# Two more products of a gated convolution mixer as split products

### What does this kernel compute?

```python
def mixer_c(h, past_c, w_in, conv_w, w_out):
    z = h @ w_in
    bg, cg, hx = jnp.split(z, 3, axis=-1)
    hc, new_past_c = causal_dwconv(cg * hx, past_c, conv_w)   # 3 taps
    return (bg * hc) @ w_out, new_past_c
```

### What does the change do?

`cg` and `outc` join the split kinds. ACT writes 16 more high slabs and reads 16 more low sums, DVE writes 16 more low slabs; the mixer's blocks get a high half (ACT), a low half (POOL) and a half-precision copy (DVE); the three slabs of the next ConvFFN that were split among the output products are now split in the common order.

```diff
-SPLIT_KINDS = ("up", "down", "hx", "bg")
+SPLIT_KINDS = ("up", "down", "cg", "hx", "bg", "outc")
 # PE
-                product(("cg", c), main(NORM_AT[2]), T - NORM_AT[2],
-                        (lambda k: pe.wait_ge(xg_ready, KD * 2 + k + 1)) if c == 0 else None)
-                split_product(("hx", c), x_split, x16, *(x_there(2) if c == 0 else ()))
+                split_product(("cg", c), x_split, x16, *(x_there(2) if c == 0 else ()))
+                split_product(("hx", c), x_split, x16)
...
-                product(("outc", m), lambda k: hv[:, k, NORM_AT[3]:T], T - NORM_AT[3],
-                        (lambda k: pe.wait_ge(result_ready, UNIT_C + k + 1)) if m == 0 else None)
+                split_product(("outc", m), hidden, hidden16,
+                              *((lambda k: pe.wait_ge(mixed_lo, k + 1), lambda k: pe.wait_ge(mixed16_ready, k + 1))
+                                if m == 0 else ()))
 # ACT
+            def mixed_high(c):
+                act.wait_ge(result_ready, UNIT_C + c + 1)
+                own = slice(begin("outc", 0), T)
+                nc.scalar.activation(hidden[:, c, 0, own], hv[:, c, own], ACT.Copy).then_inc(mixed_hi, 1)
...
             for c in range(KD):
+                split_highs("cg", c)
+                read_low("cg", c)
                 split_highs("hx", c)
                 read_low("hx", c)
                 split_highs("bg", c)
                 tap0(UNIT_C + c, cst("conv_c_w", 3 * c), begin("bg", c))
                 read_low("bg", c)
+                if c:
+                    mixed_high(c - 1)
+            mixed_high(KD - 1)
 # POOL
+            def mixed_low(c):
+                pool.wait_ge(result_ready, UNIT_C + c + 1)
+                pool.wait_ge(mixed_hi, c + 1)
+                own = slice(begin("outc", 0), T)
+                nc.gpsimd.tensor_tensor(hidden[:, c, 1, own], hv[:, c, own], hidden[:, c, 0, own].bitcast(F32),
+                                        ALU.subtract).then_inc(mixed_lo, 1)
...
 # DVE
+            def mixed_half(c):
+                dve.wait_ge(result_ready, UNIT_C + c + 1)
+                own = slice(begin("outc", 0), T)
+                half(hidden16[:, c, own], hv[:, c, own]).then_inc(mixed16_ready, 1)
...
             for c in range(KD):
                 q = UNIT_C + c
                 unit_free(q)
-                scaled(c_gate[:, q % DEPTH3, :], "cg", c)
+                scaled_split(c_gate[:, q % DEPTH3, :], "cg", c)
+                if c:
+                    split_lows("cg", c)
                 scaled_split(c_val[:, q % DEPTH3, :], "hx", c)
                 split_lows("hx", c)
                 dve.wait_ge(cin_ready, c + 1)
                 gap3(q, cst("state_c", 2 * c, 2))
                 split_lows("bg", c)
-                taps_and_factor(q, lambda k: cst("conv_c_w", 3 * c + k), 1.0, "bg", c)
-            plain_residuals(3, "outc")
+                taps_and_factor(q, lambda k: cst("conv_c_w", 3 * c + k), H_SCALE, "bg", c)
+                if c:
+                    mixed_half(c - 1)
+            split_residuals(3, "outc")
```

More of the change, by code:

```diff
@@ L346, in build @@
         hid16_ready = sem("hid16_ready")
+        mixed_hi = sem("mixed_hi")
+        mixed_lo = sem("mixed_lo")
+        mixed16_ready = sem("mixed16_ready")
         x_hi = sem("x_hi")
@@ L702, in next_norm @@
                     if m < KD and key[0] in SPLIT_KINDS:
-                        if m == 0:
+                        if m == 0 and key[0] == "down":
                             hidden_high(key[1], FF - 1)
@@ L706, in next_norm @@
                         read_low(*key, m, scale=SUM_SCALE)
-                    if norm == 3 and m in FIRST_SPLITS:
-                        split_high(first_highs(1)[FIRST_SPLITS.index(m)])
                     if m == 0:
@@ L726, in ffn @@
             def ffn(l):
-                for s in first_highs(l)[len(FIRST_SPLITS):]:
+                for s in first_highs(l)[0 if l else len(FIRST_SPLITS):]:
                     split_high(s)
@@ L922, in _ @@
                     new_c[:, 4 * c:4 * c + 4].rearrange("p (s n) -> p s n", s=2), begin("bg", c))
+                if c:
+                    mixed_low(c - 1)
+            mixed_low(KD - 1)
             for i in range(DEPTH3):
@@ L1142, in unit_free @@
                     dve.wait_ge(result_ready, q - DEPTH3 + 1)
-            def scaled(out, *key):
-                o = begin(*key)
-                dve.tensor_tensor(out[:, o:T], read(*key)[:, 0:T - o], r[:, o:T], ALU.mult).then_inc(evacuated, 1)
+            def mixed_half(c):
+                dve.wait_ge(result_ready, UNIT_C + c + 1)
+                own = slice(begin("outc", 0), T)
+                half(hidden16[:, c, own], hv[:, c, own]).then_inc(mixed16_ready, 1)
             def split_low(s):
@@ L1179, in scaled_split, with split_residuals @@
                                          ALU.mult).then_inc(evacuated, 1)
-            def down(l):
-                norm = 2 * l + 2
+            def split_residuals(norm, *kind):
                 for m in range(KD):
-                    for s in splits(LOWS_AHEAD, "down", l, m):
+                    for s in splits(LOWS_AHEAD, *kind, m):
                         split_low(s)
[L1187 to L1190, removed]
+                        if kind[0] == "down" and SPLIT_SLABS[s] == FIRST_TILE[*kind, 0] // 8 + LOWS_AHEAD:
+                            hidden_half(kind[1], FF - 1)
+                    if kind[0] == "outc" and m == 0:
+                        mixed_half(KD - 1)
+                    high, low = read_split(*kind, m)
+                    own = x[:, m, frames(begin(*kind, m))]
                     n = step(dve.scalar_tensor_tensor(own, high, SUM_SCALE, own, ALU.mult, ALU.add))
@@ L1213, in ffn @@
                     gap3(q, cst("state_f", 2 * at, 2))
-                    if j:
+                    if j or l:
                         split_lows("up", l, j)
@@ L1218, in ffn @@
                         hidden_half(l, j - 1)
-                down(l)
+                split_residuals(2 * l + 2, "down", l)
             def plain_residuals(norm, kind):
@@ L1227, in plain_residuals @@
                     if m in FIRST_SPLITS:
-                        split_low(splits(LOWS_AHEAD, "up", norm // 2, 0)[FIRST_SPLITS.index(m)])
+                        split_low(splits(LOWS_AHEAD, "up", 0, 0)[FIRST_SPLITS.index(m)])
                 x_half(norm, KD - 1)
@@ L1235, in _ @@
             mean_square("rms2")
+            split_lows("cg", 0)
             norm_rows(2)
```

### What did one profiled run look like?

The page is one execution under the profiler, slowest core; times in us unless marked ns, Lnnn a source line. Parts: engine busy times, 40 slices in busy tenths (PEclk is TensorE's granted clock), DMA queues, the critical chain, the costliest instruction groups (busy, mean ns, idle before and its releaser), DMA issues.

```text
span 421.0 us, 8960 instructions; the slowest of 8 cores (400.9 to 421.0 us)
## 1 busy us (share of the span) xinstructions
PE 394.2 (94%) x3138; PEld 372.7 (89%) x3138; DVE 298.7 (71%) x748; ACT 219.8 (52%) x482; POOL 158.6 (38%) x353
## 2 busy tenths in 40 slices
PE   6999985999999999999999999799999999999980
PEld 5994574999999999989999999799999999989980
DVE  1399999464867677688895887255877677787851
ACT  3324540574654555568885551463655555576720
POOL 1259877053632322341623455243522322330111
PEclk9988875788888888889999999888888888888885
DMA  8999892467898988999999999787877877895004
GB/s 214 337 299 358 294 325 53 129 216 222 246 266 251 274 261 253 272 268 316 332 334 240 304 313 323 197 261 241 297 248 258 293 260 252 273 269 210 1 2 52
DMA packets 30956, 103.27 MB, mean 245 GB/s; under 512 B 4576, under 2 KB 6240, under 8 KB 30816
## 3 DMA queue, kind: packets, MB, share of 16 engines
q1 hardware_dynamic: 28736, 100.56, 77.0%
q10 hardware_dynamic: 2176, 2.15, 2.4%
HBM read 101.85 MB, written 0.84 MB: 244 GB/s over the span
## 4 chain that ended last, share of the span: by engine, by line
PE 74%; DVE 10%; issue 4%; POOL 4%; DMA 3%; ACT 2%; SPq 1%; ACTq 0%; DVEq 0%; POOLq 0%
PE psum L406 34%; PE psum L426 26%; PE psum L435 13%; DVE conv L1002 4%; DMA hv<-xv_in 3%; DVE conv L999 1%; DVE w_lo L1155 1%; POOL conv L815 1%; POOL a_in L826 1%; POOL hidden L889 1%; PE psum L456 1%; SPq L377 1%; DVE v_rows L1068 0%; SPq L366 0%; PE psum L529 0%
## 5 line engine op out<-in xcount | busy, mean ns | idle before, releaser
L406 PE MATMUL psum<-xg,ring 128*128 128x138 f32 (+3 forms) x1024 | 157.0, 315 | 2.4 <-DMA ring<-slabs 1.5
L406 PEld LDWEIGHTS psum<-xg,ring 128*128 128x128 f32 x1024 | 146.4, 216 | 4.7 <-DMA ring<-slabs 2.0
L1155 DVE SCALAR_TENSOR_TENSOR w_lo<-ring,w_hi 128x1024 f16<-128x1024 f32 x104 | 127.5, 1245 | 0.0
L649 ACT ACTIVATE w_hi<-ring 128x1024 fp32r<-128x1024 f32 x104 | 107.5, 1046 | 5.5 <-PE psum L426 3.0
L426 PE MATMUL psum<-x_split,w_hi 128*128 128x272 f32 (+1 forms) x480 | 80.9, 316 | 0.0
L426 PEld LDWEIGHTS psum<-x_split,w_hi 128*128 128x128 f32 x480 | 69.4, 211 | 0.0
L426 PE MATMUL psum<-hidden,w_hi 128*128 128x272 f32 (+1 forms) x352 | 61.7, 316 | 1.8 <-POOL hidden L889 1.8
L879 POOL TENSOR_TENSOR result<-silu,factor 128x104 f32<-128x104 f32 (+1 forms) x44 | 19.1, 435 | 114.0 <-ACT silu L738 105.6
L426 PEld LDWEIGHTS psum<-hidden,w_hi 128*128 128x128 f32 x352 | 51.0, 208 | 2.3 <-POOL hidden L889 2.3
L685 ACT ACTIVATE conv_out<-conv_in,const 128x136 f32<-128x136 f32 (+1 forms) x52 | 21.2, 408 | 46.4 <-DVE conv_in L1107 46.4
L435 PE MATMUL psum<-x,w_lo 128*128 128x136 f16 (+1 forms) x480 | 42.9, 238 | 0.0
(11 more groups left out here) (109 smaller groups left out, 460.4 us busy)
## 6 DMA issues: line engine op xcount, KB each, us to landing
ring<-slabs SPq DMA_DIRECT2D x188, 512.0 KB, 5.8
mix_w<-mix ACTq DMA_DIRECT2D x1, 828.0 KB, 12.6
hv<-xv_in SPq DMA_DIRECT2D x1, 768.0 KB, 11.8
x_all<-x_in SPq DMA_DIRECT2D x4, 168.0 KB, 6.9
y<-xg SPq DMA_DIRECT2D x2, 201.0 KB, 5.5
ln_v_rows<-lnv ACTq DMA_DIRECT2D x1, 384.0 KB, 8.5
bias_s<-bs ACTq DMA_DIRECT2D x1, 276.0 KB, 13.9
const<-consts ACTq DMA_DIRECT2D x1, 258.0 KB, 6.4
```

The source lines that it names most:

```text
L406: last = nc.tensor.matmul(psum[:, bank(*key), 0:n], tile(FIRST_TILE[key] + k), rhs(k), start=k == 0, stop=k == ks - 1)
L649: nc.scalar.activation(w_hi[:, s % SPLIT_DEPTH, :], slab(n), ACT.Copy, scale=W_SCALE).then_inc(w_hi_ready, 1)
L1155: dve.scalar_tensor_tensor(w_lo[:, i, :], slab(SPLIT_SLABS[s]), W_SCALE, w_hi[:, i, :].bitcast(F32), ALU.mult, ALU.subtract).then_inc(w_lo ...
```

### What were the times without the change?

| what | value |
|---|---|
| time, median of 3 | 393.32 us (392.74 to 393.9) |
| profiled execution, span of the slowest core | 421.0 us (cores: 400.9 to 421.0) |
| PE busy | 394.2 us, 94% |
| DVE busy | 298.7 us, 71% |
| ACT busy | 219.8 us, 52% |
| POOL busy | 158.6 us, 38% |
| chain that ended last | PE 74%, DVE 10%, POOL 4%, DMA 3%, ACT 2% |
| granted PE clock, 209 to 261 us / 261.3 to 281.8 us | 1.00 / 0.87 |
| DVE passes on one 128x136 block (L1146, L1176, L1178) | 292, 286, 306 ns |
| ACT read of a low sum (L679) / copy to `x_split` (L720) / square (L722), 209 to 282 us | 277 / 316 / 298 ns |

### Did it help?

Slower: a run takes 5.9% more time than it did.

The change makes the kernel slower: the fastest execution took 415.66 us against 392.66 us, and the ratio of the times is 1.0593 (95% interval 1.0559 to 1.0627), some 23 us.

What follows compares the result with a forecast made beforehand. PE was taken to bound the mixer before, DVE its units after. Units (7 to 11 us), output stage (3), first unit (1 to 2) and outc wait (1) summed to 12 to 17 us; 12 taken gave 405.5 us, range 398 to 411 us.

Steps and rivals of the forecast that it cites:

- the price of the output stage: Output stage: ACT needs 2.3 us per tile against 1.57 us of PE and nearly 2 us per product before; costs about 3 us.
- the growth of the wait before outc: Before the first output product: the 2.55 us wait grows by the high and the low pass, about 1 us.
- the choice of 12 us: Whole kernel: 12 taken from 12 to 17 us slower, since slabs split ahead and a better clocked PE may give some back.
- PE saves 4 to 6 us: Mixer: splitting cg and outc takes some 0.3 us from each of sixteen products, 4 to 6 us of PE time.
- DVE takes over the units at 5.9 to 6.4 us, 7 to 11 us in all: Mixer's units: DVE's work rises from about 4.2 to about 5.9 us, above PE's 4.7 us; eight units get 7 to 11 us longer.
- The first unit costs 1 to 2 us: First unit: PE must wait for low halves that the plain cg used to hide, 1 to 2 us.
- The rival that PE stays the bound and the kernel reaches 388 us: Whole kernel: DVE's extra passes fit into unseen slack and PE's saving arrives, 388 us; faster by over 0.3% had chance 0.08.

### Why was the prediction wrong?

The direction and the main mechanism were right, the size was not: about 12 us were forecast (405.5 us, range to 411 us), and 23 us came (415.7 us against 392.7 us). The main cause is that DVE became the bound of the mixer's eight units (the products cg, hx and bg of one block): a unit went from 4.96 to 6.49 us, 8 x 1.53 = 12.2 of the 22.1 us that were lost between the first cg and the second plain product (gate product) of the next ConvFFN. With the three low passes of a unit on DVE, which write the low parts of the weight slabs, cut to an eighth of their columns (and the low and high passes of the output stage cut too), and all else in the units left, a unit fell to 4.74 us; with one of ACT's three high passes cut instead it stayed at 6.49 us.

The steps that failed are the price of the output stage, the growth of the wait before outc, and the choice of 12 us, the low end of a sum of 12 to 17 us, for a gain that did not come. Against the upper ends, the units with their first wait were 1.2 us short (13 us forecast, 14.2 us measured), the wait before outc 1.4 us (1 and 2.4 us) and the output stage 2.5 us (3 and 5.5 us): 5.1 us in all. Taking 12 instead of 17 cost the other 5 us.

- **PE saves 4 to 6 us.** PE's own pace gives the low end: 4.74 us a unit once DVE is relieved, 0.22 us less than before, and 1.54 us per output product where a plain one took 13.12 us / 7.1 = 1.84 us; eight of each make 4.2 us. In the changed kernel nothing of it reaches the time, since PE waits.
- **DVE takes over the units at 5.9 to 6.4 us, 7 to 11 us in all.** The right engine, a size slightly too small. Its work is 5.98 us, close to the forecast 5.9; of its 0.73 us wait for POOL 0.51 us stayed, so a unit takes 6.49 us and eight cost 12.2 us. The forecast left the size of that wait open. POOL's 128 x 32 pass lasts 1.17 us on the mean beside a low pass of DVE, and 0.26 us where the low passes are short; at 0.26 us, an estimate from these rows, POOL would be done within DVE's low pass of 1.21 us, and DVE would not wait behind it. The Trainium skill, "SBUF — State Buffer", section "SBUF: two separate sides", says that a DVE operation with two SBUF inputs and a GpSimd one that reads SBUF exclude each other for a whole instruction; the trace agrees, POOL's pass ends 0.12 us behind DVE's (244.36 and 244.24 us).
- **The first unit costs 1 to 2 us.** It waited 1.40 us for the low half of `x_split`. The second unit then waited 1.74 us for a low pass of DVE, which the prediction did not have.
- **The wait before outc grows by 1 us.** PE starts the first output product, waits for the last blocks and restarts; that stretch grew by 2.4 us (from 4.05 to 6.48 us). With the low passes of the units and both kinds of pass in the output stage short it was 4.0 us, with one high pass of a unit and the output stage's low passes short 5.6 us. So the growth comes from DVE's low passes and not from the two added copies, which stayed in both; a part of it goes through POOL, whose 128 x 102 pass before the restart lasts 1.39 us beside a low pass and 0.45 us beside a short one.
- **The output stage costs about 3 us, by ACT.** This step failed most among the terms. It counted ACT's 2.3 us per tile (1.96 us in the trace) and stopped at the last outc. The "nearly 2 us" of a plain product that it set against that was 2.2 us in its row (15.86 us for 114 of 128 matmuls, at a granted clock of 0.87), and 1.84 us at full clock. Up to the first gate product the stage lost only 1.4 us. But PE runs ahead to the next ConvFFN and waits for its input there, another 4.1 us: from the restart of outc to the second gate product the changed kernel needs 22.9 us, 17.4 us before, 5.5 us more. DVE stands right behind ACT, which the prediction did not say: with ACT's passes short the stretch took 22.9 us, with DVE's short 21.6 us, with both short (and the units' low passes short) 18.7 us.
- **Slabs split ahead and a better clocked PE in the next ConvFFN give some back, so 12 of 12 to 17 us.** No row carried this, no run shows such a gain, and the clock went the other way. After its 5.49 us wait before outc PE ran 4.6 us at half clock, 1.2 GHz, and another 3.0 us after the waits at the gate product: half of 7.6 us, at most some 3.8 us, is lost there (an estimate; ACT's pace hides a part). Before, PE kept its full clock through its 2.24 us wait. The Trainium skill, "TensorE: Matmul & The Clock Gate", section "Part 1: The HAM clock gate", has an idle PE fall to 1.2 GHz; the trace agrees. The length of a wait alone did not decide: behind the 1.40 us wait at the first cg the changed kernel kept its full clock, and with one low pass of a unit and the output stage's high passes short PE ran 7.0 us at 0.53. Without that deduction, and with the 4.1 us at the ConvFFN's start in the sum, 12 to 17 us would have become 16 to 21 us.

The rival that PE stays the bound and the kernel reaches 388 us found no support. Even with the low passes of the units and both kinds of pass in the output stage short the kernel took 396.3 us, beside 394.1 to 396.5 us of before: PE then still waits 1.40 us at the first cg and 3.0 us before outc, and runs 4.7 us at half clock behind that.

Split alone, cg made the stretch from the first cg to the second gate product 75.8 us and outc 73.7 us (62.0 us before, 84.1 us with both). Either half is a loss.

### What carries over to other kernels?

Before work moves from the bound engine to others, count each engine's instructions over one period of the loop, with the waits that will stay: an engine that is idle for 0.7 us in 5 us cannot take a pass of 1.2 us without stretching the period, whatever its mean share says (DVE: 71%). Follow a stage to the point where the next one has its input, not to its last product, and look for the engine that stands right behind the bound. A deduction for a gain that no row shows has no place in a sum.

### What did the runs show of the hardware?

- A 128 x 32 pass of POOL took 1.17 us on the mean beside DVE's low passes of 1.22 us and 0.26 us beside passes of 0.28 us. The price of a DVE pass with two SBUF inputs includes what it makes POOL wait, and what then waits for POOL.
- In the five kernels with outc split, PE's granted clock was 0.50 behind its wait before outc (3.00 to 5.60 us), and a split tile's high product took 2.14 us there, at full clock 1.25 us. Behind the 2.24 us wait of the kernel before the clock stayed at 1.00. Behind a 1.40 us wait at the first cg it stayed at 1.00 in the changed kernel and fell to 0.53 in the one with one low pass of a unit and the output stage's high passes short: how long PE waits does not alone tell whether it falls.
